# Neighbouring weight rows on one partition in the first two expert layers

### What is the reference?

```python
scores = jax.nn.sigmoid(xt @ router_w)          # 256 tokens x 16 experts
# one of four groups is picked, then the top 2 experts in it
out = jnp.zeros_like(xt)
for e in range(N_EXPERTS):
    h = jax.nn.silu(xt @ w_gate[e]) * (xt @ w_up[e])
    out = out + combine[:, e:e + 1] * (h @ w_down[e])
```

### What does the change do?

Partition p now holds rows 8p to 8p + 7 of a gate or up weight and rows 4p to 4p + 3 of a down weight, as neighbouring rows. To match, the high and low parts of x are written with their columns permuted, so that group k holds columns k, 8 + k, 16 + k and so on, and the copy of gate and up out of PSUM deals its columns by four in the same way. The multiplications themselves are not touched. `wd` in the old view stays for tokens past the capacity of an expert.

```diff
@@ -118,8 +118,9 @@
 
     caps, maxx, experts, units, lg_bank = (HALF, HALF + P), 7, 16, 2, 4
 
-    def __init__(self, tag, wg, wu, wd, layer):
+    def __init__(self, tag, wg, wu, wd, wd_rows, layer):
         self.tag, self.wg, self.wu, self.wd, self.layer = tag, wg, wu, wd, layer
+        self.wd_rows = wd_rows
 
 
 def program(nc, a, out, phases):
@@ -798,7 +799,7 @@
                     sp.wait_ge(*low(ph, e - 2, 2, 2 * half + 1))
                 elif p.prev_dn[q] is not None:
                     wait(sp, *p.prev_dn[q])
-                sp.dma_start(B.dn[q][:], ph.wd[ph.layer, e][:, 2 * half:2 * half + 2, :]).then_inc(s.dn_in[q], 16)
+                sp.dma_start(B.dn[q][:], ph.wd_rows[ph.layer, e][:, 2 * half:2 * half + 2, :]).then_inc(s.dn_in[q], 16)
 
         for e in range(ph.experts + 1):
             if e < ph.experts:
@@ -968,7 +969,8 @@
 
         act.wait_ge(*used(ph, e, part, 3))
         wait(act, s.t_done, 2 * (ph.experts * ph.r + e))
-        nc.scalar.copy(B.gut[:, part, :], PS[:, part, :]).then_inc(s.gut_out, 1)
+        nc.scalar.copy(B.gut[:, part, :].rearrange("p (c f) -> p c f", c=4),
+                       PS[:, part, :].rearrange("p (f c) -> p c f", c=4)).then_inc(s.gut_out, 1)
 
     def act_pair_silu(act, ph, e):
 
@@ -1202,18 +1204,24 @@
         pe.matmul(PS[:, ph.lg_bank + 1, 2 * E:3 * E], ones, M[:, 0, :], start=True, stop=False)
         pe.matmul(PS[:, ph.lg_bank + 1, 2 * E:3 * E], ones, M[:, 1, :], start=False, stop=True).then_inc(sem("counted"), 1)
 
+    def dealt(ph, x, t, source=False):
+
+        if not isinstance(ph, Packed):
+            return x[:, t, :]
+        return x[:, t, :].rearrange("p (c k) -> p k c" if source else "p (k c) -> p k c", k=KD)
+
     def act_x_halves(act, ph):
         for t in range(NT):
             act.wait_ge(s.x_ready, NT * (ph.ln - 1) + t + 1)
-            nc.scalar.copy(B.xhi[:, t, :], B.x[:, t, :]).then_inc(sem("x_hi"), 1)
+            nc.scalar.copy(dealt(ph, B.xhi, t), dealt(ph, B.x, t, True)).then_inc(sem("x_hi"), 1)
         table = ACT.Sigmoid if ph.experts == 16 else ACT.Exp
         nc.scalar.activation(B.small[:, 152:153], ones[:, 0:1], table)
 
     def dve_x_halves(dve, ph):
         for t in range(NT):
             dve.wait_ge(sem("x_hi"), NT * ph.r + t + 1)
-            nc.vector.tensor_tensor(B.xlo[:, t, :], B.x[:, t, :], B.xhi[:, t, :].bitcast(F32),
-                                    SUB).then_inc(sem("x_lo"), 1)
+            nc.vector.tensor_tensor(dealt(ph, B.xlo, t), dealt(ph, B.x, t, True),
+                                    dealt(ph, B.xhi, t).bitcast(F32), SUB).then_inc(sem("x_lo"), 1)
 
     def act_router(act, ph):
         E = ph.experts
@@ -2806,7 +2814,8 @@
               range(2, 7 + i), r=state["m"], own=1 - i)
         state["m"] += 1
         if f"E{i}" in which:
-            ph = Packed(f"E{i}", routed(a["w_gate"]), routed(a["w_up"]), routed(a["w_down"]), i)
+            rows = lambda w_: w_.rearrange("l e (p k) f -> l e p k f", p=P)
+            ph = Packed(f"E{i}", rows(a["w_gate"]), rows(a["w_up"]), routed(a["w_down"]), rows(a["w_down"]), i)
             ph.ln, ph.r, ph.own_moments = len(phases), state["r"], 0
             ph.gb = (a["ln2_g"][i:i + 1, :], a["ln2_b"][i:i + 1, :])
             ph.g0 = state["g"]
```

### What did one profiled run look like?

How to read it: one execution, slowest core, us unless ns; L and a number is a source line. 1 busy time by engine, 2 the same in 40 slices (tenths; PEclk the granted TensorE clock), 3 DMA queues, 4 the chain that set the end, 5 groups by cost and what they waited for, 6 DMA issues and landing times.

```text
span 2530.6 us, 30617 instructions
## 1 busy us (share of the span) xinstructions
PE 2328.5 (92%) x11058; PEld 1827.1 (72%) x11058; DVE 1749.7 (69%) x2151; ACT 1396.9 (55%) x1847; POOL 26.3 (1%) x39
## 2 busy tenths in 40 slices
PE   7889999798999988897999798999999999999897
PEld 5777887686788866755887466888887887788543
DVE  2578999445899974525544466998997998899302
ACT  2448888233688853313443354777776777677200
POOL 0000000000000000010000000000000000000000
PEclk9979999898899998858999898999999999999799
DMA  7369998353899963205561107999998999999584
GB/s 258 106 223 358 354 359 313 110 184 116 311 347 355 354 213 112 67 29 183 188 214 50 55 1 255 366 326 326 367 366 301 366 353 309 346 359 311 186 268 165
DMA packets 406187, 621.79 MB, mean 246 GB/s; under 512 B 11828, under 2 KB 291604, under 8 KB 406040
## 3 DMA queue, kind: packets, MB, share of 16 engines
q1 hardware_dynamic: 399328, 606.56, 69.6%
q0 software_dynamic: 3408, 11.46, 1.3%
q10 hardware_dynamic: 3304, 1.78, 0.3%
HBM read 618.71 MB, written 1.06 MB: 245 GB/s over the span
## 4 chain that ended last, share of the span: by engine, by line
PE 68%; DVE 17%; DMA 5%; issue 5%; ACT 4%; SPq 0%; DVEq 0%; ACTq 0%
PE ps L455 21%; PE ps L485 10%; DVE block_lo L1076 8%; PE ps L1671 6%; PE ps L827 4%; DMA gu_raw<-moe_w_up 4%; PE ps L1666 3%; PE ps L1450 2%; PE ps L900 2%; PE ps L842 2%; ACT block_hi L965 2%; PE ps L858 1%; DVE y_lo L1102 1%; PE ps L1678 1%; PE ps L497 1%
## 5 line engine op out<-in xcount | busy, mean ns | idle before, releaser
L665 DVE TENSOR_TENSOR gu_lo<-gu_raw,gu_hi 128x1024 fp32r<-128x1024 f32 x396 | 467.2, 1221 | 79.0 <-ACT gu_hi L574 76.0
L574 ACT CAST gu_hi<-gu_raw 128x1024 fp32r<-128x1024 f32 x396 | 395.2, 1049 | 31.0 <-PE ps L455 16.5
L1076 DVE TENSOR_TENSOR block_lo<-gu_raw,block_hi 128x1024 fp32r<-128x1024 f32 x256 | 298.4, 1217 | 9.8 <-ACT block_hi L965 8.1
L455 PE MATMUL ps<-gu_hi,xe_hi 128*128 128x512 f32 x704 | 285.2, 405 | 10.6 <-DVE gu_lo L665 7.2
L455 PE MATMUL ps<-gu_hi,xe_lo 128*128 128x512 f32 x704 | 277.2, 394 | 0.0
L455 PE MATMUL ps<-gu_lo,xe_hi 128*128 128x512 f32 x704 | 276.4, 393 | 0.0
L965 ACT CAST block_hi<-gu_raw 128x1024 fp32r<-128x1024 f32 x256 | 252.5, 1050 | 10.8 <-PE ps L827 9.5
L679 DVE TENSOR_TENSOR dn_lo<-dn_raw,dn_hi 128x1024 fp32r<-128x1024 f32 x198 | 234.6, 1218 | 18.1 <-ACT dn_hi L581 18.0
L581 ACT CAST dn_hi<-dn_raw 128x1024 fp32r<-128x1024 f32 x198 | 200.2, 1048 | 24.3 <-PE ps L485 23.8
L827 PE MATMUL ps<-block_hi,pair_x 128*128 128x512 f32 x512 | 206.0, 402 | 0.0
L827 PE MATMUL ps<-block_lo,pair_x 128*128 128x512 f32 x512 | 202.4, 395 | 0.0
(11 more groups left out here) (417 smaller groups left out, 4219.3 us busy)
## 6 DMA issues: line engine op xcount, KB each, us to landing
gu_raw<-moe_w_gate SPq DMA_DIRECT2D x99, 1024.0 KB, 7.6
gu_raw<-moe_w_up SPq DMA_DIRECT2D x99, 1024.0 KB, 10.2
dn_raw<-moe_w_down SPq DMA_DIRECT2D x99, 1024.0 KB, 11.8
gu_raw<-w_gate SPq DMA_DIRECT2D x64, 1024.0 KB, 7.6
gu_raw<-w_up SPq DMA_DIRECT2D x64, 1024.0 KB, 7.6
dn_raw<-w_down SPq DMA_DIRECT2D x64, 1024.0 KB, 7.4
gu_raw<-even_w_in SPq DMA_DIRECT2D x12, 1024.0 KB, 10.9
gu_raw<-ffn_w_gate SPq DMA_DIRECT2D x11, 1024.0 KB, 5.4
```

What stands on the lines that cost most here:

```text
L455: mm = pe.matmul(gu_bank(t), left(ph, k, t, pa, b), (B.guhi, B.gulo)[pw][:, k, :], start=(k == 0 and n == 0), stop=(k == KD - 1 and n == 2 ...
L574: nc.scalar.copy(B.guhi[:, 2 * kg:2 * kg + 2, :], B.gu[q][:, 2 * kg:2 * kg + 2, :]).then_inc(s.gu_hi, 1)
L665: nc.vector.tensor_tensor(B.gulo[:, r, :], B.gu[q][:, r, :], B.guhi[:, r, :].bitcast(F32), SUB).then_inc(s.gu_lo, 1)
L1076: nc.vector.tensor_tensor(B.wlo[:, b, :], raw_block(ph, e, part, kg)[0], B.whi[:, b, :].bitcast(F32), SUB).then_inc(s.dn_lo if part == 2 e ...
```

### How long did it take before?

| | value |
|---|---|
| time, median of 3 (lowest to highest) | 2533.16 us (2532.54 to 2539.58) |
| time of the profiled execution | 2532.43 us |
| its span in the profile | 2530.6 us |
| granted TensorE clock, mean | 0.938 |
| TensorE busy | 2328.5 us (92%) |
| VectorE busy | 1749.7 us (69%) |
| ScalarE busy | 1396.9 us (55%) |
| DMA packets, bytes | 406187, 621.79 MB, mean 246 GB/s |
| of them under 2 KB, under 8 KB | 291604, 406040 |

### What happened to the run time?

Change in run time: +0.25%.

The kernel became slower by a quarter of a per cent: 2538.27 us (median of 20 runs, 2532.16 to 2546.11) against 2533.26 us (median of 20, 2527.03 to 2540.99), a ratio of 1.0025 with a 95% interval of 1.0017 to 1.0034. The difference of the medians is 5.0 us; the interval stands for 4.3 to 8.6 us.

A forecast was written before the change was run, and what follows sets the result against it. The prediction took the routed layers' experts to be bound by TensorE, the full DMA queue being prefetch. It summed 2533.2 + 0 for the loads + 1 for the halves + under 1 for the copies = 2535 us, range 2529 to 2548.

The forecast's parts named there:

- Longer runs bring about 0 us: Gate, up and down loads of the experts: faster landing frees queue time that nobody waits for, about 0 us.
- The dealing copy out of PSUM costs under 1 us: ScalarE's copies of gate or up, two per expert: 0.1 to 0.2 us more each, mostly hidden; under 1 us.
- The halves of x grow by a tenth to a third, 0.5 to 1.5 us on the path: x_lo on VectorE ahead of the router's turned copy: two of 1220 ns per layer, 4.9 us in all, growing 0.5 to 1.5.
- The strongest way to slower: Strided reads at half rate: x_lo's add 4.9 us, PSUM copies delaying block_hi in 32 experts 18.6; 2557 us.
- less than 0.3% of change as the likeliest: Whole kernel: chance 0.72 for a time within 0.3%, against 0.07 for faster and 0.21 for slower.

### Why was the prediction right, and where a step of it was off?

The measured cause: the permuted halves of x read SBUF with a step, which made them 1.6 to 2 times as long, and they stood ahead of the router in each of the two layers. With those halves alone (dealt by 4), and neither long loads nor the dealing copy, the kernel took 2539.53 us against 2531.41, ratio 1.0028 (1.0011 to 1.0044). With the whole change but the halves undone it took 2532.05 us against 2533.47, ratio 0.9993 (0.9976 to 1.0009). Both of these multiply mismatched columns in the expert layers, with as many overflow matmuls as the kernel before (176); the next one does not. With the whole change and the halves moved behind the copy that the router waits for, it took 2531.76 us against 2533.47, ratio 0.9996 (0.9986 to 1.0006).

**Longer runs bring about 0 us: right.** It was argued from a DMA share of 1.00 without one wait for a load: the full queue is prefetch. After the change, between 200 and 420 us, 10667 packets moved 77.26 MB where 32461 had moved 77.83, at 351 GB/s against 354, loads landed 0.2 to 0.5 us sooner, and the waits between engines stayed as they were (VectorE for ScalarE's cast 8.2 us in 14 waits in both). The kernel with the long runs and plain halves was at 0.9993 of the time before, with an interval from 6 us less to 2 us more.

**The dealing copy out of PSUM costs under 1 us: right.** The copy took 582 ns with its step of 16 bytes and 583 without, so nothing had to be hidden.

**The halves of x grow by a tenth to a third, 0.5 to 1.5 us on the path: this step failed, by its size.** It counted the low half on VectorE and let it grow by that much. The low half went from 1220 to 2003 ns (+64%), the high half from 1049 to about 2080 (+98%). The sum also left out ScalarE: x_lo follows x_hi, and a slow x_hi starts it later. VectorE stood idle 1.06 us for it, and the chain now runs x_hi 2.13, x_lo 1.92, x_lo 1.99. In the kernel before, the halves were done about when TensorE had turned x (141.44 us, the copy began at 141.72), so there was no slack to take the growth up. The path grew by 2.59 us in each layer, 5.2 us in both, where 0.5 to 1.5 was forecast for both. The place was right: VectorE, ahead of the copy that the router needs.

The Trainium skill, "SBUF — State Buffer", section "Door 1: The DMA port swizzle", says that SBUF is read in lines of 16 bytes, that full rate takes at least two hits on a line, and that an access that crosses to another line pays. A step of 16 bytes takes a new line for each float, like one of 32 bytes, and the traces agree: 2069 and 1970 ns against 2082 and 2003. The same passage says that float32 may step by 4 elements for free; here that step doubled x_hi, and the measurement decides.

**The strongest way to slower, half rate with 4.9 us from the x_lo's and 18.6 us from the PSUM copies: only its first part came.** The halves came near half rate, and cost 5.2 us on the two short paths. The copies did not slow, so 2557 us was far off.

**The total, 2535 us within 2529 to 2548, and less than 0.3% of change as the likeliest: right**, with 2538.27 us, and 3 us too low at its centre, because the one term that mattered was sized at 0.5 to 1.5 us and the path grew by 5.2. There was luck in the 0.3%: the ratio of 1.0025 has an interval up to 1.0034, a later set of runs gave 1.0032, and in the profiles only 3.2 of the 5.2 us were left at the third mixer, after changes of TensorE's clock that the forecast did not consider.

**Where the rest of it lies.** In the traces the 5.2 us of the two paths do not stay 5.2. In the second layer TensorE stood idle 5.01 us ahead of the router's matmuls, not 1.32, and ran them at the lower of its two levels. The router's matmuls there, kernel before and kernel after (start, us; in brackets idle before):

```profile
617.99 4.81 PE L1193 MATMUL ps<-router_w,xT 128*128 128x16 f32 x32 [1.32 <-DVE xT L1601]
...
626.42 7.01 PE L1195 MATMUL ps<-router_w,xT 128*128 128x16 f32 x32 [5.01 <-DVE xT L1609]
```

Windows of the kernel before, then of the kernel after (columns: length; busy of PE, PEld, DVE, ACT, POOL; granted clock, DMA share, GB/s): first the router's matmuls, then 20 us near the end of that layer, which begin 19.63 us after the start of its last eight low blocks in both kernels.

```profile
618.00:622.80 4.80, 4.80 (x33) 4.80 (x34) 0.00 (x0) 0.00 (x0) 0.00 (x0) 0.75 0.17 66
920.00:940.00 20.00, 14.76 (x55) 12.01 (x54) 8.04 (x8) 8.08 (x9) 0.00 (x0) 0.78 0.63 197
```

```profile
626.40:633.40 7.00, 6.98 (x33) 6.99 (x33) 0.00 (x0) 0.00 (x0) 0.00 (x0) 0.50 0.01 2
929.24:949.24 20.00, 14.61 (x65) 10.30 (x64) 10.40 (x10) 8.08 (x9) 0.00 (x0) 1.00 0.61 194
```

The 32 matmuls took 7.01 us at 0.50, which is 1.2 GHz, and 4.81 us at a mean of 0.75 before: 2.2 us lost. But in the 20 us near the end of the layer the clock was 1.00 and not 0.78, and the stretch from the last eight low blocks (909.61 us, before 900.37) to the third mixer (963.86 us, before 958.54) took 54.25 us, not 58.17: 3.9 us came back. Both were so in all five profiles with the late router, and in none of the other three. So the kernel after lost 3.7 us in the first layer (475.00 to 478.68 us from one normalising step to the next), 1.1 more than its path grew, from a cause that stays open. It won back 0.5 in the second (2.6 and 2.2 lost at the router, 3.9 won at the end and 1.4 on the way there), and stood 3.2 us behind at the third mixer (824.77 us from the first normalising step against 821.61). The 5.0 us of the timed runs are 1.8 more, the lower end of their interval, 4.3 us, is still 1.1 more, and in a later set of runs the medians lay 7.0 us apart. In the two profiled executions, 2532.43 and 2537.47 us, the sum closes: 2.2 us before the first normalising step, 3.2 from it to the third mixer, and 0.3 back after that. So a part lies at the start: two profiles of the kernel after and the one with the halves dealt by 8 alone reach the first normalising step 1.8 to 2.4 us late, before any changed instruction of TensorE, VectorE or ScalarE has run. In these three the granted clock was 0.86 to 0.88 from 20 to 40 us and 0.91 from 80 to 100, against 0.91 to 0.94 and 1.00 in the other five. The other five are the kernel before, the two profiles with the halves dealt by 4, the kernel with the new loads and plain halves, and the whole change with the halves moved back, so the late start follows neither the slow halves nor the long loads nor both together. What sets it, and what the last layers add in a median of many executions, stays open.

### What carries over to other kernels?

A DMA share of 1.00 was no limit here, because no engine waited for a landing; ask the waits, and only then lengthen the runs. A change of layout is paid by whoever makes the operand fit: look for the instructions that take up the permutation, and for what stands behind them, because ScalarE, idle for 45% of the span, was on the path here. If they are slow, place them under work of another engine before giving the layout up: that took the ratio from 1.0025 to 0.9996 (in separate sets of runs), though even so the longer runs gained nothing.

### What did the runs show of the hardware?

- A float32 read from SBUF with a step of 16 or 32 bytes, written without one, took ScalarE 2.0 times as long (1049 to 2069 and 2082 ns for 1024 columns) and VectorE 1.6 times (1220 to 1970 and 2003, one of its two operands stepped). Going from 16 to 32 bytes added 13 and 33 ns.
- ScalarE read 512 columns of PSUM with a step of 16 bytes in 582 ns, as long as without one.
- Runs of 8 KB in place of 2 and 4 KB cut the packets by two thirds and left the rate as it was, 351 against 354 GB/s.
- With the router 2.5 to 2.6 us later, TensorE's clock changed at other places in the second layer: 2.2 us were lost at the router's matmuls (7.01 us at a granted clock of 0.50, not 4.81 at a mean of 0.75) and 3.9 us came back at the end of the layer (1.00, not 0.78), in five profiles of five.
